# More weight buffers, a one-pass first normalization, and the residual laid by ScalarE in a two-block transformer kernel

**Profiler page.** One profiled execution on the slowest core, in us unless ns is written; L12 is line 12 of the kernel. 1 busy time (PEld: TensorE's weight loads), 2 busy tenths in 40 slices (PEclk: granted clock), 3 DMA queues, 4 the chain that ended last, 5 costly groups with the idle time before them and its releaser, 6 DMA issues. The chain is left out here.

```text
span 1646.8 us, 22888 instructions
## 1 busy us (share of the span) xinstructions
PE 1584.4 (96%) x9612; PEld 1215.1 (74%) x9612; DVE 824.1 (50%) x1424; ACT 674.3 (41%) x1067; POOL 12.4 (1%) x25
## 2 busy tenths in 40 slices
PE   7999999999988999999999998999999999999999
PEld 6998997444434889999643443778999987899998
DVE  7676666210105567656511110777655558665554
ACT  5456543111113445554211111566554456745443
POOL 1000000000000000000000000000000000000000
PEclk9999999999999999999999999999999999899999
DMA  7552549899998444355899999532555544245552
GB/s 290 178 178 105 203 179 359 324 389 422 418 421 328 142 173 154 118 192 229 324 390 410 420 418 421 197 109 97 178 185 199 179 158 153 100 154 188 196 179 103
DMA packets 57359, 393.70 MB, mean 239 GB/s; under 512 B 6476, under 2 KB 6476, under 8 KB 13084
## 3 DMA queue, kind: packets, MB, share of 16 engines
q1 hardware_dynamic: 54720, 380.30, 60.4%
q0 software_dynamic: 2384, 10.54, 1.8%
q10 hardware_dynamic: 144, 1.30, 0.2%
HBM read 391.07 MB, written 1.05 MB: 238 GB/s over the span
## 5 line engine op out<-in xcount | busy, mean ns | idle before, releaser
L1805 DVE TENSOR_TENSOR ring_rounded<-ring_sb,ring_rounded 128x2048 fp32r<-128x2048 f32 (+3 forms) x180 | 385.8, 2154 | 203.8 <-ACT ring_rounded L1403 203.4
L1403 ACT ACTIVATE ring_rounded<-ring_sb 128x2048 fp32r<-128x2048 f32 (+3 forms) x180 | 322.6, 1805 | 182.1 <-PE psum L637 150.3
L637 PE MATMUL psum<-xT_hi_rounded,ring_rounded 128*128 128x256 f32 x1920 | 348.5, 283 | 0.0
L637 PEld LDWEIGHTS psum<-xT_hi_rounded,ring_rounded 128*128 128x128 f32 x1920 | 298.9, 192 | 0.7
L637 PE MATMUL psum<-ring_rounded,region_rounded 128*128 128x512 f32 x1184 | 287.5, 392 | 0.0
L637 PE MATMUL psum<-xT_lo_rounded,ring_rounded 128*128 128x256 f32 x960 | 274.2, 286 | 0.5 <-DVE ring_rounded L1805 0.5
L637 PE MATMUL psum<-ring_sb,region_sb 128*64 128x512 f32 x1168 | 260.5, 595 | 13.4 <-DMA ring_sb<-in_weights 11.6
L637 PEld LDWEIGHTS psum<-ring_rounded,region_rounded 128*128 128x128 f32 x1184 | 220.9, 188 | 46.4
L637 PE MATMUL psum<-ring_rounded,xT_hi_rounded 128*128 128x512 f32 (+4 forms) x832 | 230.6, 355 | 11.9 <-DVE ring_rounded L1805 10.1
L637 PEld LDWEIGHTS psum<-ring_sb,region_sb 128*64 128x64 f32 x1168 | 81.1, 137 | 180.1 <-issue 159.4
L637 PEld LDWEIGHTS psum<-xT_lo_rounded,ring_rounded 128*128 128x128 f32 x960 | 183.8, 191 | 3.4 <-issue 2.5
(11 more groups left out here) (252 smaller groups left out, 1318.1 us busy)
## 6 DMA issues: line engine op xcount, KB each, us to landing
ring_sb<-in_weights SPq DMA_DIRECT2D x294, 1024.0 KB, 6.3
region_sb<-in_weights SPq DMA_DIRECT2D x16, 1024.0 KB, 12.4
xT_hi_sb<-in_weights SPq DMA_DIRECT2D x14, 1024.0 KB, 14.0
xT_lo_sb<-in_weights SPq DMA_DIRECT2D x14, 1024.0 KB, 14.8
ring_sb<-in_weights SPq DMA_DIRECT2D x16, 768.0 KB, 4.4
ring_sb<-in_weights SPq DMA_DIRECT2D x8, 584.0 KB, 11.9
ring_sb<-in_weights SPq DMA_DIRECT2D x4, 536.0 KB, 5.4
region_sb<-in_pool_band POOLq DMA_DIRECT2D x2, 1024.0 KB, 5.9
```

Source lines behind the costliest of these rows:

```text
L637: return nc.tensor.matmul(dst, lhsT, rhs, start=first, stop=last, skip_group_check=True)
L1403: nc.scalar.activation(rounded(piece.hi), piece.raw, ACT.Copy).then_inc(hi_made, 1)
L1805: nc.vector.tensor_tensor(rounded(piece.raw), piece.raw, reread(piece.hi), ALU.subtract).then_inc(lo_made, 1)
```

**Starting point.**

- median of 3 runs (lowest to highest): 1649.69 us (1649.27 to 1652.38)
- the profiled execution: own time, span: 1648.24 us, 1646.8 us
- TensorE busy: 1584.4 us (96%), 9612 instructions
- VectorE busy, ScalarE busy: 824.1 us (50%), 674.3 us (41%)
- granted TensorE clock, mean: 0.992
- weight queue (q1): 380.30 MB, 60.4% of 16 engines' span
- TensorE waits for DMA of ring pieces, whole span: 11.6 us, 16 times, longest 1.9 us

**Reference program.**

```python
for l in range(DEPTH):                                    # DEPTH = 2
    mix = token_mixing(x, mem, positions, w_in[l], b_in[l], ...)
    x = layer_norm(DN_ALPHA * x + mix, ln1_g[l], ln1_b[l])
    ffn = moe(x.reshape(B * S, D), w_router, router_bias, w1[l], w3[l], w2[l]).reshape(B, S, D)
    x = layer_norm(DN_ALPHA * x + ffn, ln2_g[l], ln2_b[l])
```

**Modification.** Nine rooms aside instead of six: three more parts of `region`. Seven take the first pieces after the ring; the two that are needed soonest by other data (`memory_kv`, `tokensT[1]`) take pieces 29 and 19 of the stage, and from piece 26 three rooms are used again and again. `sel` is split into quarters, three of which are computed during pair 1. The first normalization writes (x - mean) / root in one pass per block, block 0 as soon as its own half is there; gain and bias are folded into the router's weights (gain) and an added product (bias), into ScalarE's copies of the dispatched tokens, and applied to x itself by VectorE after the first quarter of `sel`. ScalarE writes DN_ALPHA * x into the four banks after the first dispatch, and TensorE's four products with the scaled identity are gone.

```diff
-ASIDE_ORDER = (0, 1, 5, 2, 3, 4)
-NORM_ROOM, STAYING = 2, (2, 3, 4)
+NORM_ROOM, STAYING = 2, (3, 4, 2)
+FIRST_PLACES = {9: 7, 10: 3, 11: 8, 12: 4, 13: 5, 14: 6, 15: 2, 19: 1, 29: 0}
+REUSED_FROM = 26
-ASIDE = 6
+ASIDE = 9
...
-        for n, place in enumerate(ASIDE_ORDER):
-            plan[experts_at + RING + n] += (place,)
-        at = experts_at + RING + ASIDE + RING
+        for n, place in FIRST_PLACES.items():
+            plan[experts_at + n] += (place,)
+        at = experts_at + REUSED_FROM
...
-            at += RING + len(staying)
+            at += RING + len(staying) + (at == experts_at + REUSED_FROM)
...
-                      region[:, out_at:out_at + 2 * D]]
+                      region[:, out_at:out_at + 2 * D], region[:, y_rest_at:y_rest_at + 2 * D], region[:, hidden_at:hidden_at + 2 * D],
+                      region[:, sel_at + TB * S:sel_at + TB * S + 2 * D]]
...
         def tensor_route(l):
-            pe_busy(8)
-            pe_turn_x(l, 1, [x_normed.at(l, b) for b in range(TB)])
-            pe_busy(2)
...
+            for c in range(KC):
+                matmul(psum[0:E, ir, 0:S], router_w[:, c, :], ln_cols[:, l, 1, c:c + 1].to_broadcast([P, S]), c == 0, False)
+            pe_turn_x(l, 1, [x_normed.at(l, b) for b in range(TB)])
+            pe_busy(4)
...
         def pe_gather(l, pair):
...
-                        matmul(held[:, b, half * BANK:(half + 1) * BANK], const("residual"), x[:, b, half * BANK:(half + 1) * BANK],
-                               True, False)
+                        pe.wait_ge(*residual_laid.at(l, b))
...
         def scalar_experts(l, steps):
...
-                    nc.scalar.activation(tokensT[quarter % 2][:, c:c + 2, :], psum[:, i, :].rearrange("p (c t) -> p c t", c=2),
-                                         ACT.Copy).then_inc(dispatched.sem, 1)
+                    for k in (c, c + 1):
+                        nc.scalar.activation(tokensT[quarter % 2][:, k, :], psum[:, i, (k - c) * S:(k - c + 1) * S], ACT.Identity,
+                                             scale=ln_cols[:, l, 0, k:k + 1], bias=ln_cols[:, l, 1, k:k + 1]).then_inc(dispatched.sem, 1)
...
                 dispatch_out(0)
+                for b in range(TB):
+                    for half in range(2):
+                        a.wait_ge(*x_added.at(l, b * 2 + half))
+                    a.wait_ge(*x_added.at(l, 5 + b))
+                    nc.scalar.activation(held[:, b, :], x[:, b, :], ACT.Copy, scale=DN_ALPHA).then_inc(residual_laid.sem, 1)
...
                     nc.vector.bn_stats(stats_[:, b, half, :], (held if phase else x)[:, b, cols]).then_inc(*vs.next())
+                    if phase == 0 and half:
+                        vs.settle()
+                        nc.vector.bn_aggr(moments[:, b, :], stats_[:, b, :, :].rearrange("p k s -> p (k s)")).then_inc(ln_aggregated.sem, 1)
+                        v.wait_ge(*ln_aggregated.at(l, b))
+                        v.wait_ge(*ln_rooted.at(l, b))
+                        nc.vector.reciprocal(root[:, b:b + 1], root[:, b:b + 1]).then_inc(*vs.next())
+                        vs.settle()
+                        nc.vector.tensor_scalar(x[:, b, :], x[:, b, :], moments[:, b, 0:1], root[:, b:b + 1], ALU.subtract,
+                                                ALU.mult).then_inc(x_normed.sem, 1)
...
-            for e0, e1 in ((0, E // 4), (E // 4, E)):
...
+            choose_slots(0)
+            v.wait_ge(norm_in.sem, 32 * (2 * l + 1))
+            for b in range(TB):
+                nc.vector.tensor_tensor(x[:, b, :], x[:, b, :], norm_rows[:, 0, :], ALU.mult).then_inc(*((x_added.sem, 1) if b else vs.next()))
+            vs.settle()
+            v.wait_ge(*x_added.at(l, 4))
+            for b in range(TB):
+                nc.vector.tensor_tensor(x[:, b, :], x[:, b, :], norm_rows[:, 1, :], ALU.add).then_inc(x_added.sem, 1)
...
-                    ring.open_aside(ring_first[l], [mem_out.last(l), merged.last(l), x_normed.at(l, 1), router_read, router_read,
-                                                    merged.last(l)])
+                    ring.open_aside(ring_first[l], [mem_out.last(l), merged.last(l), x_added.at(l, 6), router_read, router_read,
+                                                    merged.last(l), merged.last(l), merged.last(l), dense.of(("mixed", l, 1, 1))[1]])
```

More of the change, by code:

```diff
@@ L186, with __init__ @@
 class Ring:
-    def __init__(self, slots, loaded, plan, aside, aside_loaded):
+    def __init__(self, slots, loaded, plan, aside, aside_loaded, landed_there):
         self.slots, self.loaded, self.aside_loaded = slots, loaded, aside_loaded
         self.pieces, self.released, self.loads, self.aside_ready, self.aside_released = [], {}, [0] * len(slots), {}, {}
-        position, aside_loads, in_room = 0, [0] * len(aside), {}
+        position, aside_loads, in_room = 0, list(landed_there), {}
         for source, split, place in plan:
@@ L441, in build_program @@
         cut[0] = 0
-        sel = part(TB, N_EXPERTS, SLOTS)
+        sel_at = cut[0]
+        sel = [part(TB, 4, SLOTS) for _ in range(4)]
         selT = [part(TB, P) for _ in range(2)]
         tokensT = [part(KC, 4 * SLOTS) for _ in range(2)]
-        opened = [part(D_EXPERT) for _ in range(2)]
-        hidden_rows = [part(D_EXPERT) for _ in range(2)]
+        opened, hidden_rows = [part(D_EXPERT)], [part(D_EXPERT)]
+        hidden_at = cut[0]
+        opened.append(part(D_EXPERT))
+        hidden_rows.append(part(D_EXPERT))
         expertT = [part(4, P) for _ in range(2)]
         out_at = cut[0]
+        assert out_at - hidden_at == 2 * D
         expert_out = [part(D) for _ in range(2)]
@@ L451, in build_program @@
         late_w = [part(KC, P), part(KC, P), part(D)]
+        y_rest_at = cut[0] - D
         late_gate = part(S)
         late_up = [part(S), part(S)]
-        late_gatesT = part(S, rows=N_EXPERTS)
         late_rest = part(TB, N_EXPERTS)
         assert cut[0] <= norm_at
+        late_gatesT = region[0:N_EXPERTS, norm_at + 2 * D + TB * D:norm_at + 2 * D + TB * D + S]
         x_upper = shaped(region[:, norm_at + 2 * D:norm_at + 2 * D + TB * D], TB, D)
@@ L503, in build_program @@
         router_w = two_faced("router_w", KC, N_EXPERTS)
-        router_parts = [two_faced("router_hi", KC, N_EXPERTS), router_w]
+        router_parts = [two_faced("router_hi", KC, N_EXPERTS), two_faced("router_lo", KC, N_EXPERTS)]
+        ln_cols = sb("ln_cols", DEPTH, 2, KC)
         positions = sb("positions", TB, dt=I32)
@@ L547, in build_program @@
                       norm_rows.rearrange("p k n -> p (k n)"), xT[0].rearrange("p c t -> p (c t)"), xT[1].rearrange("p c t -> p (c t)"),
-                      region[:, out_at:out_at + 2 * D]]
+                      region[:, out_at:out_at + 2 * D], region[:, y_rest_at:y_rest_at + 2 * D], region[:, hidden_at:hidden_at + 2 * D],
+                      region[:, sel_at + TB * S:sel_at + TB * S + 2 * D]]
+        region_in = [sem(f"region_in{n}") for n in range(KC // 2)]
         ring = Ring(slots_of_ring, [sem(f"ring_in{i}") for i in range(RING)], [(packed(piece), split, place) for piece, split, place in plan],
-                    aside_room, [sem(f"aside_in{i}") for i in range(ASIDE)])
+                    aside_room, [sem("aside_in0"), region_in[0], *(sem(f"aside_in{i}") for i in range(2, 6)), *region_in[1:4]],
+                    (0, 1, 0, 0, 0, 0, 1, 1, 1))
         hi_made, lo_made = sem("weights_hi"), sem("weights_lo")
@@ L561, in build_program @@
             sem(n) for n in ("x_in", "consts_in", "params_in", "router_in", "positions_in", "out_stored"))
-        turned_in = [sem(f"x_turned_in{n}") for n in range(KC // 2)]
         bias_in, mem_in, band_in, norm_in = (signal(n, 1) for n in ("bias_in", "mem_in", "band_in", "norm_in"))
@@ L567, in landed @@
             return s.sem, 16 * loads * (l + 1)
-        xT_hi, xT_lo, x_normed, x_added = (signal(n, c) for n, c in (("xT_hi", 8), ("xT_lo", 8), ("x_normed", 4), ("x_added", 6)))
-        ln_aggregated, ln_rooted = signal("ln_aggregated", 2), signal("ln_rooted", 2)
+        xT_hi, xT_lo, x_normed, x_added = (signal(n, c) for n, c in (("xT_hi", 8), ("xT_lo", 8), ("x_normed", 4), ("x_added", 9)))
+        residual_laid = signal("residual_laid", 2)
+        ln_aggregated, ln_rooted = signal("ln_aggregated", 3), signal("ln_rooted", 3)
         z_made = signal("z_made", 2 * len(Z_CUTS))
-        angle_ranged, angle_made, router_hi_made, router_lo_made = (
-            signal(n, c) for n, c in (("angle_ranged", 4), ("angle_made", 4), ("router_hi", 1), ("router_lo", 1)))
+        angle_ranged, angle_made, router_hi_made, router_parted = (
+            signal(n, c) for n, c in (("angle_ranged", 4), ("angle_made", 4), ("router_hi", 1), ("router_parted", 2)))
         iq_roped, iqT_made, ik_roped, ikT_made = (
@@ L592, in build_program @@
         router_opened, scores_made, mask_made, slots_made, sel_made = (
```

(102 more changed lines are left out.)

**Predicted.** The prediction took the weight stream to bound the end of each expert stage; its lead of 6 to 7 us per layer, 13 in two, from 1649.7 gave 1636.5 us, range 1629 to 1642.

**After the run.** New time over old: 0.9918, so faster.

The changed kernel takes 1636.74 us (median of 4 runs, 1635.89 to 1640.43) against 1650.7 us of the kernel before in the same comparison: ratio 0.9918, 95% interval 0.9904 to 0.9932, 14 us less. Its profiled execution took 1635.89 us, with a span of 1634.3 us and a mean granted clock of 0.994.

A forecast was written before the change was run, and what follows sets the result against it.

The forecast's parts named there:

- the stream is the limit, and is 6 to 7 us ahead per layer: Expert stage per first-block layer: weight stream at 420 GB/s limits the end; the change puts it 6 to 7 us ahead.
- the first normalization at 3 us less 0.35: First normalization, two passes instead of four, block 0's ahead of block 1's statistics: 3 us earlier, finer ScalarE copies return 0.35.
- the rooms as the carrier: Further rooms carry the queue over the stream's idle 6.9 and 7.6 us before TensorE eats, and later dips of some 2 us.
- most of the residual's 3 us is swallowed: Residual products gone from TensorE save 3 us, but TensorE will meet the stream again, so most of that is lost.
- the four products at 0.75 us each: TensorE's residual products: four pairs of 1.02 us, pipelined 0.75 us each, 3 us in all.
- without the new hole it is near 1631: Second piece beyond the ring waits for a room until about 281 us: hole of some 2.5 us; without it near 1631 us.
- The prediction had bounded it by 1.28: The first normalization's pass on VectorE, one per block: at most 1.28 us each.

**Why the time came out as predicted, and where its parts did not.**

**The main cause.** In each of the two expert stages the stream of weights, at 420 GB/s, decides the end, and the change keeps it from standing still early on, before and during TensorE's first work with the experts' weights. Between 250 and 360 us the mean rate rose from 361 to 390 GB/s, which is worth 7.6 us at the later rate, and the last run of weight products of layer 0 began 7.0 us earlier; that of layer 1 was 12.8 us earlier, 5.8 more. The spans of the two profiles differ by 12.5 us, the medians by 14. In seven variants of the kernel, whose first weight product in layer 0 lay up to 4.7 us apart, that last run followed the stream's lead within 0.6 us, and not the start. In layer 1 the ends keep the order of the bytes too, but they lie up to 4.1 us further ahead than the bytes of 765 to 875 us account for.

**Who keeps it going: three parts, in roughly equal shares.** The parts are the further buffers ("rooms"), the one-pass normalization, by which TensorE starts earlier, and the residual written by ScalarE, which shortens the first gather. Each time is counted against the kernel before in the same comparison. With TensorE's start and gather as before and the rooms changed, the kernel took 4.3 us less (1645.1 us, ratio 0.9974, 0.9963 to 0.9985); with the earlier start too, 9.4 less (1640.3); with the residual on ScalarE too, 14.0 less (1636.7). So in this order the rooms give 4.3, the start 5.1 and the residual 4.6. In the other order, with six rooms and the residual's products left and only the normalization changed, it took 5.0 us less (1644.4 us, 0.9967, 0.9956 to 0.9979); with the residual on ScalarE 9.8 less (1639.9); with nine rooms 14.0. That gives 5.0, 4.9 and 4.1. The first share of each order is uncertain by some 2 us and the others by 3 to 4, so their order of size isn't shown. The kernel with only the normalization changed holds a little of the rooms too, since the room of the norm's rows was filled later and without a wait there.

**Right: the stream is the limit, and is 6 to 7 us ahead per layer.** The prediction said 13 us in two layers and 1636.5 us; 12.8 us at the end of layer 1's stage and 1636.7 us were measured. It also counted the first normalization at 3 us less 0.35. From the end of the token mixing to the first weight product of layer 0 it was 28.38 us before and 25.94 after, 2.4 us less. In absolute time the changed kernel's profile shows only 1.8 us, as its mix ended 0.7 us later than before; four profiles with the same code up to there show 2.6 to 2.9.

**Wrong: the rooms as the carrier.** The prediction had the further rooms carry the stream over the 6.9 us for which it stood in layer 0 before TensorE began. Alone they give 4.3 of the 14 us, and with six rooms kept 9.8 of the 14 were there. The pause before TensorE starts depends on how many buffers there are and also on when the first is given back: with six rooms the rate in the window from 290 us was 197 GB/s, against 129 before, as TensorE started 2.9 us earlier.

**Not borne out: "most of the residual's 3 us is swallowed".** The prediction argued that TensorE meets the stream again, so that its own savings vanish in later waits for weights, and it counted the four products at 0.75 us each. They took 0.86 us each, 3.4 us a layer. And up to the end of the first gather, at about 344 us before the change, TensorE's time isn't free: while it gathers it frees no buffer, and once the pieces issued before have come the stream stands. In the changed kernel they just last: the window from 340 us has 421 GB/s. With the products put back it has 315, and with six rooms as well 274. Of 6.9 us of products in two layers 4.5 us counted with six rooms and 3.6 with nine, taken straight between the medians of the two kernels. Both figures are uncertain by 3 to 4 us, so it isn't excluded that most of the time was swallowed with nine rooms; what was measured is about half. The same with the start: 9.2 us of filler ahead of the first dispatch cost 5.7 us, and with the products put back 5.5 us of filler cost 4.8.

**Wrong: "without the new hole it is near 1631".** The hole was seen about in the place and size that was foretold. Piece 10 of the stage was issued at 282.68 us, as soon as its room was free, and the piece behind it, whose room had been free since the mix, at 283.05; the window from 280 us had 307 GB/s, 2.7 us short of the full rate. The Trainium skill has the reason in "DMA: Bandwidth & Descriptors", section "Anatomy of one DMA — SWDGE (gpsimd) path": the DMA engines do not wait on semaphores, a wait is made on the issuing sequencer ahead of the dispatch. By that, one that waits holds all that stand behind it, and the trace agrees with its 283.05. But with the rooms of pieces 10 and 11 exchanged this window rose to 394 GB/s and the next fell from 382 to 289, and the ratio to the kernel before stayed the same (0.9917 and 0.9918; 1631 us would be 0.9887, below the interval of 0.9894 to 0.9939). Until TensorE gives the first buffer back, the stream can only fill what buffers there are, so closing the hole only moved the pause.

**Luck in the number.** The rooms were put too high and the residual too low, by about the same. The measured total doesn't vouch for the split that was given for it.

**Open.** How the share of the normalization divides between its one pass and the later fill of a room wasn't tried, nor a kernel with six rooms in exactly the old order, as the norm's rows are read later now. The split of `sel` into quarters was in all variants, so its own effect isn't known. Whether the exchange of two rooms is a small gain is open too: the medians differ by 2.2 us.

**What to carry to other kernels.**

Where a prefetched stream is the limit of a stage, count the bytes of its first part and compare the mean rates: in one layer here this told the end within 0.6 us, in the other it gave the order of the variants and up to 4 us too little. A consumer's time isn't off the path just because it waits for data later on: while the buffers are full it frees none, and if that lasts longer than the pieces already issued, the stream loses time. And a hole in the prefetch before the consumer starts cost little or nothing here, as the buffers were full soon after in any case, so look for the first release before you look for the first hole.

**What was not expected of the hardware.**

VectorE's pass with one tensor and two per-partition scalars took 0.81 us for 128x1024 in fp32, where the form with a second tensor took 1.28 us and a plain product of two tensors 1.22. The prediction had bounded it by 1.28. The Trainium skill says in "VectorE: DVE Perf Modes", section "The perf-mode tier table (the rule you actually need)", that in fp32 from SBUF `tensor_scalar` runs at twice the rate of `tensor_tensor`; the trace agrees in direction, with 0.81 against 1.22 us at this width, 1.5 times.

A scaling copy of ScalarE from SBUF into two PSUM banks, 128x1024 in fp32, took 1.0 us, and the two of layer 0 ended at 298.46 us, more than 30 us ahead of the gather that needs them:

```profile
296.49 1.97 ACT L1654 ACTIVATE psum<-x_sb 128x1024 f32<-128x1024 f32 x2
```
